# A residual stream that is no longer multiplied by alpha: gates divided by it, the layer norm's constant divided by its square

## The edit

The multiplication of H by alpha on ScalarE is gone, and so are the two on VectorE that put alpha into the first layer norm's gain and shift. The gates of both layers are divided by alpha by one more VectorE instruction each, with a wait ahead of it; the layer norms' constant is divided by alpha squared. The semaphore that counted the scaled tiles is left only for the second layer.

```diff
-    put("eps", np.tile(np.array([1e-5, 1e-6]), (P, 1)))
+    put("eps", np.tile(np.array([1e-5 / ALPHA ** 2, 1e-6]), (P, 1)))
 ...
             evac_in("a_in", from_a)
-            for j in range(KT):
-                act.wait_ge(u_ok, j + 1)
-                a(H[:, j, :], H[:, j, :], ACT.Copy, scale=ALPHA).then_inc(alpha_ok, 1)
 ...
             def take_gates(l):
                 dve.wait_ge(col_done, CHUNKS[f"ada{l}"] + 6)
-                take_columns(l, 16, 24).then_inc(mod_ok, 1)
+                take_columns(l, 16, 24).then_inc(gate_in, 1)
+                dve.wait_ge(gate_in, l + 1)
+                v.tensor_scalar(mod[:, l, 16:24, :], mod[:, l, 16:24, :], 1.0 / ALPHA, None, ALU.mult).then_inc(mod_ok, 1)
 ...
-            def residual(stage, l, parts, base):
+            def residual(stage, l, parts):
                 dve.wait_ge(mod_ok, 2 * l + 2)
                 for m in range(KT):
                     dve.wait_ge(st[stage], m + 1)
-                    dve.wait_ge(alpha_ok, base + m + 1)
+                    if l == 1:
+                        dve.wait_ge(kept_ok, m + 1)
 ...
             settle()
-            step(v.tensor_scalar(g0, g0, ALPHA, None, ALU.mult))
-            step(v.tensor_scalar(b0, b0, ALPHA, None, ALU.mult))
-            settle()
-            residual("a_out", 0, ((0, S), (S, T)), 0)
+            residual("a_out", 0, ((0, S), (S, T)))
 ...
                 v.tensor_scalar(H[:, j, 0:S], H[:, j, 0:S], vc("ln_g", j), vc("ln_b", j), ALU.mult, ALU.add
-                                ).then_inc(alpha_ok, 1)
+                                ).then_inc(kept_ok, 1)
 ...
-            residual("b_out", 1, ((0, S),), KT)
+            residual("b_out", 1, ((0, S),))
```

More of the change, by code:

```diff
@@ L283, in build @@
         tk.update({(n, "dve"): sem(f"{n}_taken_dve") for n in ("a_out", "b_out", "c_out")})
-        mod_ok, u_ok, alpha_ok = sem("mod_ok"), sem("u_ok"), sem("alpha_ok")
+        mod_ok, u_ok, kept_ok, gate_in = sem("mod_ok"), sem("u_ok"), sem("kept_ok"), sem("gate_in")
         rot_done, rope_ok, swap_ok = sem("rot_done"), sem("rope_ok"), sem("swap_ok")
```

## The program it belongs to

```python
DEEPNORM_ALPHA = (2.0 * DEPTH) ** 0.25        # DEPTH = 2, so 1.414

def layer_norm(x, g, b):
    mu = jnp.mean(xf, axis=-1, keepdims=True)
    var = jnp.mean(jnp.square(xf - mu), axis=-1, keepdims=True)
    y = (xf - mu) * lax.rsqrt(var + LN_EPS)   # LN_EPS = 1e-5
    return y * g + b

for i in range(DEPTH):
    shift, scale, gate = jnp.split(silu_c @ w_ada[i] + b_ada[i], 3, axis=-1)
    ...
    u = h * (1.0 + scale[:, None, :]) + shift[:, None, :]
    y, yc = mixer_a(...) if i == 0 else mixer_b(...)
    h = layer_norm(DEEPNORM_ALPHA * h + gate[:, None, :] * y, ln_g[i], ln_b[i])
    if i < DEPTH - 1:
        hc = layer_norm(DEEPNORM_ALPHA * hc + gate_c * yc, ln_g[i], ln_b[i])
```

## Baseline

| what | before |
|---|---|
| time, median of 3 runs | 1345.72 us (1345.46 to 1346.96) |
| the profiled execution | 1347.59 us, span 1345.4 us |
| PE busy | 1250.6 us (93%) |
| VectorE (DVE) busy | 404.5 us (30%) |
| ScalarE (ACT) busy | 293.8 us (22%) |
| chain of work that ended last | PE 71%, DMA 18%, ACT 5%, DVE 3% |
| mean granted TensorE clock | 0.958 of full speed |

### Profiler output for the unedited kernel

How to read it: one execution, slowest core, us unless ns; L and a number is a source line. 1 busy time by engine, 2 the same in 40 slices (tenths; PEclk the granted TensorE clock), 3 DMA queues, 4 the chain that set the end, 5 groups by cost and what they waited for, 6 DMA issues and landing times.

```text
span 1345.4 us, 14800 instructions
## 1 busy us (share of the span) xinstructions
PE 1250.6 (93%) x6028; PEld 705.3 (52%) x6028; DVE 404.5 (30%) x966; ACT 293.8 (22%) x627; POOL 18.8 (1%) x27
## 2 busy tenths in 40 slices
PE   4899999999989999899899798999999999999993
PEld 2446435654465446657687477544454444445432
DVE  1211008851230000590429923121122121122213
ACT  0000028860130001471310333111111111111102
POOL 0000000000001000120000000000000000000000
PEclk8799998999989999899999897999999999999996
DMA  8921520025233222428624656669999999999950
GB/s 300 389 108 63 188 103 23 1 104 210 99 136 102 91 97 73 149 37 281 224 95 156 250 209 254 253 253 422 429 429 429 429 428 429 429 429 429 429 249 35
DMA packets 80782, 310.81 MB, mean 231 GB/s; under 512 B 17872, under 2 KB 18203, under 8 KB 68440
## 3 DMA queue, kind: packets, MB, share of 16 engines
q1 hardware_dynamic: 77792, 309.56, 58.6%
q10 hardware_dynamic: 2856, 0.33, 0.2%
q0 software_dynamic: 80, 0.15, 0.0%
HBM read 308.86 MB, written 1.17 MB: 230 GB/s over the span
## 4 chain that ended last, share of the span: by engine, by line
PE 71%; DMA 18%; ACT 5%; DVE 3%; SPq 2%; issue 1%; ACTq 0%; DVEq 0%
PE ps L538 22%; DMA ring<-in_w_exp_up 16%; PE ps L771 11%; PE ps L638 8%; PE ps L534 6%; PE ps L602 3%; PE ps L592 3%; PE ps L798 3%; PE ps L656 3%; PE ps L493 3%; ACT probT L909 3%; PE ps L744 2%; PE ps L753 2%; PE ps L582 1%; PE ps L502 1%
## 5 line engine op out<-in xcount | busy, mean ns | idle before, releaser
L538 PE MATMUL ps<-U,ring 128*128 128x256 f32 (+1 forms) x928 | 298.9, 483 | 10.8 <-ACT U L935 5.5
L538 PEld LDWEIGHTS ps<-U,ring 128*128 128x128 f32 x928 | 178.2, 193 | 124.8 <-issue 103.5
L771 PE MATMUL ps<-ring,prob 128*64 128x512 f32 x976 | 217.8, 593 | 6.0 <-DMA ring<-in_w_exp_up 5.2
L771 PEld LDWEIGHTS ps<-ring,prob 128*64 128x64 f32 x976 | 71.5, 137 | 144.4 <-issue 131.4
L798 PE MATMUL ps<-ring,prob 128*64 128x512 f32 x512 | 113.4, 595 | 0.0
L638 PE MATMUL ps<-U,ring 128*128 128x256 f32 (+1 forms) x384 | 110.9, 451 | 0.0
L638 PEld LDWEIGHTS ps<-U,ring 128*128 128x128 f32 x384 | 72.7, 190 | 36.6 <-issue 30.1
L534 PE MATMUL ps<-ring,U 128*128 128x512 f32 (+1 forms) x224 | 83.1, 531 | 0.0
L1479 DVE TENSOR_TENSOR prob<-ps,prob 128x512 f32<-128x512 f32 x16 | 17.2, 1077 | 203.2 <-PE ps L771 203.2
L798 PEld LDWEIGHTS ps<-ring,prob 128*64 128x64 f32 x512 | 35.3, 137 | 66.6 <-issue 66.6
L744 PEld LDWEIGHTS ps<-bias,U 128*128 128x128 f32 x512 | 61.2, 199 | 13.7 <-issue 13.7
(11 more groups left out here) (197 smaller groups left out, 945.0 us busy)
## 6 DMA issues: line engine op xcount, KB each, us to landing
ring<-in_w_exp_down SPq DMA_DIRECT2D x32, 2048.0 KB, 12.2
ring<-in_w_exp_up SPq DMA_DIRECT2D x31, 2048.0 KB, 17.3
ring<-in_w_exp_gate SPq DMA_DIRECT2D x30, 2048.0 KB, 15.4
ring<-in_w_ada SPq DMA_DIRECT2D x12, 2048.0 KB, 13.0
ring<-in_w_mod SPq DMA_DIRECT2D x12, 2048.0 KB, 8.3
ring<-in_b_w_in SPq DMA_DIRECT2D x8, 2048.0 KB, 7.9
ring<-in_a_w_in SPq DMA_DIRECT2D x5, 2048.0 KB, 19.8
ring<-in_w_in SPq DMA_DIRECT2D x5, 2048.0 KB, 8.2
```

The source lines that it names most:

```text
L538: last = mm(ps[:, b, 0:wid], w[:, col:col + P], src[:, k, 0:wid], start=(k == 0), stop=(k == KT - 1))
L771: last = mm(ps[x * CAP:(x + 1) * CAP, 2 + i, :], xg[:, k, x * CAP:(x + 1) * CAP], chunk(n, 2 * i + x)[0][:, k, :], start=(k == 0), stop=(k ...
```

## On the chip

The edit hardly moved the run time (-0.24%).

| what | before | after |
|---|---|---|
| median, 18 runs each | 1347.15 us (1344.6 to 1348.27) | 1343.4 us (1341.08 to 1346.12) |
| ratio | | 0.9976 (95%: 0.9969 to 0.9984) |
| the profiled execution | 1347.59 us, span 1345.4 us | 1341.47 us, span 1339.7 us |
| mean granted TensorE clock | 0.958 | 0.963 |

The change makes the kernel faster by 0.24%, 3.2 us of 1347.15 us, with an interval of 2.2 to 4.2 us; the two medians lie 3.75 us apart. The spans of the two profiled executions differ by 5.7 us, so part of that distance is chance between executions, and the rest of the document has to keep the two apart. The same holds for the clocks in the last line, which are those of the two profiled executions: over 50 runs of the kernel before the mean granted clock averaged 0.960 (0.957 to 0.963), over the 18 of the kernel after 0.961 (0.957 to 0.964).

What follows compares the result with a forecast made beforehand. The prediction took ScalarE's order ahead of the first exponential as the limit at the first attention's start. With clock and VectorE edits at nothing, 1345.72 - 2.15 gave 1343.6 us, expected between 1342.0 and 1345.3 us.

Steps and rivals of the forecast that it cites:

- What bounds the start of the first attention: Start of first attention: ScalarE's order, not VectorE, is the limit; row maximum ready at 200.50 us, first exponential at 202.70 us.
- How much of the 4.25 us counts: ScalarE ahead of the first exponential: of 4.25 us removed, 2.15 us counts, as the exponential would start near 200.55 us.
- I expect no return from the clock.: TensorE behind the first attention's pause: the four matmuls still take 2.08 us, so the clock adds no gain.
- The sum: Whole kernel: 1345.72 - 2.15 = 1343.6 us, a gain of 0.16%.
- The predicted time, 1343.6 us: Whole kernel: the forecast time, expected between 1342.0 and 1345.3 us.
- The edits on VectorE at zero: VectorE: two added gate instructions and two removed ones are small, with idle time around them; put at zero.
- The shift is handed on to the end: From first attention to the end: TensorE's progress releases the expert weights' loads, so the whole stage chain moves up 2.15 us.
- The way to the other side: After the pause: worse clock or weight-load phase, TensorE some 3 us more at the lower level, ending near 1346.6 us.

## Looking back

### Why the time came out at the forecast while the gain was larger

The main cause of the measured outcome: ScalarE no longer makes its eight passes over H between the last evacuation of the first projection and the first exponential. Without them TensorE's pause ahead of its third scores is 3.03 us instead of 5.19. With eight such passes put back into the changed kernel the whole gain was gone (1346.1 us, ratio 0.9998), and with the passes kept but moved into ScalarE's idle time the kernel before reached the same gain (1343.0 us, ratio 0.9979). The kernel before took 1346.21 us beside these two, and both intervals are within 0.11% of their ratio.

Point by point:

- **What bounds the start of the first attention.** The prediction named ScalarE's order: in the kernel before the row maximum is ready at 200.50 us and the exponential begins at 202.70 us. Right. After the change ScalarE waits 2.00 us for the row maximum.
- **How much of the 4.25 us counts.** The prediction took 2.15 us, since the exponential's table load moves forward and the rest of the removed time turns into that wait. TensorE's pause fell from 5.19 to 3.03 us, 2.16 us. Right to 0.01 us. With four of the eight passes put back the pause was 3.12 us, so the first half of the work taken away was worth 2.08 us of pause and the second half 0.08 us.
- **"I expect no return from the clock."** This is the step that failed. The prediction compared the pause before the change (5.19 us, then four matmuls in 2.08 us) with the second attention's (2.74 us, then also 2.08 us), and took it that the pause left after the change would bring the clock down as well. In the profiled run of the changed kernel the granted clock stayed at 1.00 (2.4 GHz) through the pause and the stretch behind it, where before it had fallen to 0.50 (1.2 GHz); the 33 matmuls after the pause took 4.62 us instead of 6.35, another 1.73 us. Five extra matmuls put into the long pause of the kernel before, with nothing of the change, kept the clock up and gave the same 4.62 us; that kernel was faster by 0.1% (ratio 0.9990, 0.9981 to 0.9999), about 1.35 us. The interval of that run only just leaves no gain out.
- **The sum.** The measured gain is 3.2 us (2.2 to 4.2), not 2.15. The trace of this stretch has 2.16 + 1.73 = 3.89 us; the measured gain lies between 2.15 and 3.89, as it would if the clock's part came in some executions and not in others. That last point is argued, not shown by a count over runs. The mean clocks of the runs lean the same way: by its granted clock of 0.78 in the pause of 5.19 us and of 0.64 in the 6.35 us behind it, the fall takes (0.22 x 5.19 + 0.36 x 6.35) / 1345.4 = 0.0025 off an execution's mean, while the averages over all runs differ by under 0.001 (0.960 before, 0.961 after). Falls in other places enter these averages too.
- **The predicted time, 1343.6 us, against 1343.4 measured.** This is luck. The base of the forecast was 1345.72 us from three runs, and the kernel before measured 1347.15 us over 18. The medians then lie 3.75 us apart where 2.15 was forecast, and the base, too low by 1.4 us, hid most of the missing 1.6. With the clock's part at nothing, a chance of 0.70 stood on a change of less than 0.2% and 0.26 on a larger gain; the measured gain was 0.24%.
- **The edits on VectorE at zero.** Right. The added instruction of the first layer takes 0.17 us, ahead of some 55 us of waiting. With these edits in place and the passes put back, nothing was gained or lost (ratio 0.9998).
- **The shift is handed on to the end.** Right. The profiled runs differed by 5.91 us where the expert weights' loads begin to set the pace and by 5.7 us at the end.
- **The way to the other side** (some 3 us more at the lower clock after the pause, which would cost more than the 2.15 us and end near 1346.6 us) did not happen. Its price was also too high: in the kernel before the stretch behind the pause ran 6.35 us at a mean clock of 0.64, and that cost 1.73 us, so 3 us at the lower level cost less than the shorter pause gives.

On the table load the Trainium skill, page "ScalarE: Activation LUTs", section "What ACT_TABLE_LOAD costs", states about 1283 ns for the load and about 1380 ns of drain besides. The first number agrees with the 1.28 us here. The second is not seen in this place: with the passes in front, the load began at 201.40 us and the first exponential at 202.70 us, 1.30 us later. Here the measurement decides.

### What to carry to other kernels

Work that "has to be done anyway" on an engine off the critical path costs time right ahead of a point where that engine is the next link; before removing it, see whether it can move into the engine's idle time a few instructions earlier, which was worth the same here. Count a removed block only up to the next wait that ends last (2.16 of 4.25 us), and then ask about the clock: a shorter pause of TensorE can give back a second sum behind it (1.73 us in the profiled execution). A single pause's outcome is no rule for another one, so give the clock its own term and its own chance.

### What the runs showed of the hardware

The pause at the second attention was 2.73 to 2.74 us in all eight profiled kernels, with the same instructions around it, and the four matmuls right behind it took 2.08 us (lower level) in four of them and 1.13 us in the other four. One of these four fell to the lower level a little later:

```profile
549.29 1.13 PE L583 MATMUL ps<-K,Q 64*128 64x512 f32 x4 [2.74 <-ACT prob L895]
552.23 2.08 PE L583 MATMUL ps<-K,Q 64*128 64x512 f32 x4
```

From the first scores of that attention to the last products it took 57.96 us where the clock stayed up and 60.35 us in the kernel before. So the length of a pause alone does not decide, and identical code differs by over 2 us in one place. At the first attention the three profiled runs with a pause of 3.04 to 3.12 us kept the clock, and the two with 5.19 and 5.20 us lost it; five profiles don't show that it always comes out so. The Trainium skill, page "TensorE: Matmul & The Clock Gate", section "Part 1: The HAM clock gate", says that the hardware's look at TensorE's activity runs free of the kernel's start, so that the point of the change varies between runs; the split of four to four behind one and the same pause agrees with that.

A second surprise was the price of an f32 matmul of 128x512: each one in the program stands as two records of 0.44 us, 9.71 us for eleven.
